# A merged attention and delta-rule loop: scores of rounded products one unit ahead, another order of query tiles

### What does this kernel compute?

```python
def window_attend(q, qpos, k, v, kpos):
    ...
    s = jnp.einsum('bqghd,bkgd->bghqk', qg, k) * B_SCALE
    d = qpos[:, None] - kpos[None, :]
    mask = (d >= 0) & (d < WINDOW) & (kpos[None, :] >= 0)      # WINDOW = 512
    p = masked_softmax(s, mask)
    return jnp.einsum('bghqk,bkgd->bqghd', p, v).reshape(B_, Q, B_HEADS, B_DH)

def nsa_mixer(q, kv_new, gates, hist, win_buf, pos0):
    ...
    o_cmp, imp = nsa_compressed(q, qpos, full[:, :, 0], full[:, :, 1])   # keys averaged over 32 positions
    idx = nsa_select_blocks(imp, qpos, Tk)
    o_sel = nsa_selected(q, qpos, full[:, :, 2], full[:, :, 3], idx)     # causal attention on chosen blocks
    ...
    o = gates[..., 0:1] * o_cmp + gates[..., 1:2] * o_sel + gates[..., 2:3] * o_win
```

### What does the change do?

The query tiles come in the order 0, 7, 1, 6, 2, 5, 3, 4. Selected and averaged and window scores are each two products of rounded float32 (`F32R`) with 128 rows instead of one float32 product with 64 rows: the first has the rounded queries on both halves, against the rounded keys and what rounding left of them; the second has what rounding left of the queries. The key tiles are made once, ahead of the loop, the query tiles in every unit. Both scores of a unit are issued during the unit before. The output of a pair lies in the bank through which the weights are transposed, so all products with the values come after the last transpose of the pair, and the next pair's first transpose comes after the eviction.

```diff
-    ORDER = tuple(range(TT))
+    ORDER = (0, 7, 1, 6, 2, 5, 3, 4)
...
-        O = s_win[:, 672:672 + P]
+        O = r.ps[:, 4, 0:P]
...
+            def score(dst, g, keys):
+
+                pe.matmul(dst, QQ[g][:, 0, :], keys, start=True, stop=False)
+                return pe.matmul(dst, QQ[g][:, 1, :], keys, start=False, stop=True)
...
             def scores_sel(i, j):
...
-                    mm = pe.matmul(s_sel[:, s:e], QS[rows, pos % 2, :], r.H[rows, K_SEL, s:e], start=True, stop=True)
+                    mm = score(s_sel[:, s:e], g, KSEL[g][:, s:e])
...
             def scores_win(i, j):
...
-                pe.wait_ge(o_kept, i * TT + (j // 2 + 1))
...
-                    pe.matmul(s_win[:, s:e], QS[rows, pos % 2, :], r.H[rows, K_WIN, lo + s:lo + e], start=True,
-                              stop=True)
...
+                    score(s_win[:, s:e], g, KWIN[g][:, lo + s:lo + e])
+                score(s_win[:, 640:672], g, KCMP[g][:]).then_inc(win_scored, 1)
...
             def turn_sel(i, j, n):
...
+                if n == 0:
+                    pe.wait_ge(o_kept, i * TT + (j // 2 + 1))
...
             def values_sel(i, j):
...
-                pe.wait_ge(kept, i * GT + (first[j] + len(sel_groups(t)) + 1))
+                pe.wait_ge(kept, i * GT + (first[j + 1] + 1))
...
@@ TensorE, order of a unit
-                        scores_win(i, j)
+                        scores_sel(i, j + 1)
                         turn_sel(i, j, 0)
                         delta(c, step(3 * u + 1 - u % 2))
                         turn_sel(i, j, 1)
                         pages_mean(c, u)
-                        scores_sel(i, j + 1)
+                        scores_win(i, j + 1)
                         if u % 2:
+                            turn_win(i, j, 0)
                             delta(c, step(3 * u + 1))
-                            turn_win(i, j, 0)
+                            turn_win(i, j, 1)
+                            pages_turn(c, u)
                             values_sel(i, j)
-                            turn_win(i, j, 1)
+                            values_win(i, j)
                             delta(c, step(3 * u + 2))
-                            pages_turn(c, u)
-                            values_win(i, j)
                             pages_score(c, u)
...
@@ ScalarE, ahead of the loop and order of a unit
+            def round_q(i, j):
...
+                for rows in (other, own_):
+                    mm = act.activation(QQ[g][rows, 0, :], raw_q(i, pos, own_), ACT.Copy, scale=0.125)
+                mm.then_inc(q_rounded, 1)
...
+                act.copy(tile0[0:64, :], r.H[0:64, raw, 0:T]).then_inc(k_rounded, 1)
+                act.copy(high[64:128, :], r.H[64:128, raw, 0:T]).then_inc(k_rounded, 1)
...
+                act.wait_ge(k_lowered, 2 * n + 2)
+                act.copy(tile1[64:128, :], r.H[64:128, raw, 0:T]).then_inc(k_ready, 1)
...
+                        exp_win(i, j)
                         if u % 2 == 0:
                             delta(c, step(3 * u))
                         keep_sel(i, j, 0)
-                        exp_win(i, j)
+                        round_q(i, j)
                         if u > 1:
                             delta(c, step(3 * u + 1 - u % 2))
                         keep_sel(i, j, 1)
+                        exp_sel(i, j + 1)
...
+                        keep_win(i, j, 0)
                         if u % 2:
                             delta(c, step(3 * u + 1))
-                        keep_win(i, j, 0)
...
-                        exp_sel(i, j + 1)
                         keep_win(i, j, 1)
...
@@ VectorE, ahead of the loop and order of a unit
+            def lower_q(i, j):
...
+                v.scalar_tensor_tensor(out=QQ[g][own_, 1, :], in0=raw_q(i, pos, own_), scalar=0.125,
+                                       in1=QQ[g][own_, 0, :].bitcast(F32), op0=ALU.mult,
+                                       op1=ALU.subtract).then_inc(q_ready, 1)
...
+                v.tensor_tensor(tile0[64:128, :], r.H[0:64, raw, 0:T], tile0[0:64, :].bitcast(F32),
+                                ALU.subtract).then_inc(k_lowered, 1)
...
+                v.tensor_tensor(tile1[0:64, :], r.H[64:128, raw, 0:T], high[64:128, :].bitcast(F32),
+                                ALU.subtract).then_inc(k_lowered, 1)
...
-                        if j and j % 2 == 0:
-                            evict(i, j - 1)
                         if u % 2 == 0 and u:
                             scores_kept(c, u - 1)
                         if u % 2 == 0:
                             delta(c, step(3 * u))
-                        max_win(i, j)
+                        max_sel(i, j + 1)
                         if u > 1:
                             delta(c, step(3 * u + 1 - u % 2))
                         weigh_win(i, j)
                         if u == 1:
                             delta(c, 2)
+                        lower_q(i, j)
                         pages_kept(c, u)
-                        max_sel(i, j + 1)
+                        max_win(i, j + 1)
...
                         weigh_sel(i, j + 1)
                         if j % 2:
-                            fetch_after(i, j)
+                            fetch(i, (j - 1) // 2 + 2)
+                            evict(i, j)
...
-                evict(i, NU - 1)
```

More of the change, by code:

```diff
@@ L1392, in even_core_phase @@
         kcb, vcbT, vcb = sb("kcb", [P, 32]), sb("vcbT", [P, 32]), sb("vcb", [32, P])
-        QS = sb("q", [P, 2, P])
         gates = sb("gates", [P, 2, 2, 3])
@@ L1407, in even_core_phase @@
         A32, D32, DT32, PS32 = [room(4, 32) for _ in range(4)]
+        key_tile = lambda name, at_: nc.alloc_sbuf_tensor_at("ec_" + name, [P, T], F32R, offset=r.h_base + at_ * N * 4)
+        q_tiles = lambda name, offset: nc.alloc_sbuf_tensor_at("ec_" + name, [P, 2, P], F32R, offset=offset)
+        KSEL = [key_tile("ksel0", SMALL), key_tile("ksel1", K_SEL)]
+        KWIN = [sb("kwin0", [P, T], F32R), key_tile("kwin1", K_WIN)]
+        am = room(8 * P)
+        sel_high = nc.alloc_sbuf_tensor_at("ec_sel_high", [P, T], F32R, offset=r.x_base + (at[0] - 8 * P) * 4)
+        QQ = [q_tiles("q0", r.x_base + at[0] * 4), q_tiles("q1", r.h_base + (V_WIN * N + 6 * P) * 4)]
+        room(2 * P)
+        KCMP = [nc.alloc_sbuf_tensor_at(f"ec_kcmp{g}", [P, 32], F32R, offset=r.x_base + (at[0] + 32 * g) * 4)
+                for g in range(2)]
+        room(64)
         decay_mask, pool32, ng = sb("decay_mask", [P, P]), sb("pool32", [P, 32]), sb("ng", [P, 1])
@@ L1411, in even_core_phase @@
         Q32 = sb("q32", [P, NS, 32])
[L1412 to L1415, removed]
+        SQ = sb("sq", [P, 8, P])
+        RN, win_high = ctx.enter_context(twin(nc, "ec_rn", [P, 8, P]))
+        win_high = win_high[:].rearrange("p h n -> p (h n)")
+        QT, KTd, VT, GB, BB, DL, DLB, EG, QG, QK, KE, S = [
+            sb(n, [P, 4, P]) for n in ("qt", "kt", "vt", "gb", "bb", "dl", "dlb", "eg", "qg", "qk", "kd", "s")]
         AM = am.rearrange("p (u h n) -> p u h n", u=2, h=4)
@@ L1419, in even_core_phase @@
         AT, Dm, DT, PS, KBG, RO = BB, QT, KTd, DLB, VT, GB
-        WT, VN, OS = SQ[:, 0:4, :], RN[:, 0:4, :], RN[:, 4:8, :]
+        WT, VB, VN, OS = SQ[:, 0:4, :], SQ[:, 4:8, :], RN[:, 0:4, :], RN[:, 4:8, :]
         tk, e4, bg = sb("tk", [P, 12]), sb("e4", [P, 8]), sb("bg", [P, 4])
@@ L1446, in even_core_phase @@
         shifted = nc.alloc_semaphore("es_shifted")
+        k_rounded, k_lowered, k_ready, kc_rounded, kc_ready, q_rounded = [nc.alloc_semaphore("ec_" + s) for s in (
+            "k_rounded", "k_lowered", "k_ready", "kc_rounded", "kc_ready", "q_rounded")]
         cleared, ordered, a32_ready = [nc.alloc_semaphore("ed_" + s) for s in ("cleared", "ordered", "a32_ready")]
@@ L1473, in d_bank, with raw_q @@
             return 6 if lv % 2 else 7
+        def raw_q(i, pos, rows):
+            t = ORDER[pos % TT]
+            return flat[rows, bass.ds(i * N + (pos // TT * N + Q_B * N + t * P), P)]
         def spans(t):
@@ L1582, in _ @@
         def _(pe):
+            def score(dst, g, keys):
+                pe.matmul(dst, QQ[g][:, 0, :], keys, start=True, stop=False)
+                return pe.matmul(dst, QQ[g][:, 1, :], keys, start=False, stop=True)
             def scores_sel(i, j):
                 t, g = UNITS[j]
-                rows, pos = slice(64 * g, 64 * g + 64), j // 2
                 lo, hi = spans(t)
-                pe.wait_ge(q_ready, i * TT + (pos + 1))
+                pe.wait_ge(q_ready, i * NU + (j + 1))
                 pe.wait_ge(sel_exped, i * NU + (j + 1))
@@ L1595, in scores_win @@
                 t, g = UNITS[j]
-                rows, pos = slice(64 * g, 64 * g + 64), j // 2
                 lo, hi = spans(t)
+                pe.wait_ge(q_ready, i * NU + (j + 1))
                 pe.wait_ge(win_exped, i * NU + (j + 1))
-                pe.wait_ge(o_kept, i * TT + (j // 2 + 1))
                 for s in range(0, hi - lo, 512):
```

(73 more changed lines are left out.)

### What does the profiler show before the change?

The page is one execution under the profiler, slowest core; times in us unless marked ns, Lnnn a source line. Parts: engine busy times, 40 slices in busy tenths (PEclk is TensorE's granted clock), DMA queues, the critical chain, the costliest instruction groups (busy, mean ns, idle before and its releaser), DMA issues. The chain is left out here.

```text
span 3434.0 us, 60729 instructions
## 1 busy us (share of the span) xinstructions
PE 3197.2 (93%) x24452; PEld 2914.9 (85%) x24452; DVE 1254.9 (37%) x2496; ACT 689.4 (20%) x1455; POOL 992.3 (29%) x643
## 2 busy tenths in 40 slices
PE   7999698989888689999999999999789999999998
PEld 7999456566656589999998998998679999998998
DVE  6721666666666325000004217112874200004023
ACT  1000444444444213000001103000431200001011
POOL 2543111111110152233223342331463322332332
PEclk9999899999989699999999999999899999999999
DMA  4121333333332840111111112111340111111112
GB/s 139 43 49 32 117 107 93 105 92 105 98 104 73 273 148 25 51 60 61 61 37 51 43 49 76 55 43 38 99 148 19 50 45 41 49 49 42 48 46 76
DMA packets 328883, 252.18 MB, mean 73 GB/s; under 512 B 28624, under 2 KB 322393, under 8 KB 326932
## 3 DMA queue, kind: packets, MB, share of 16 engines
q1 hardware_dynamic: 327308, 238.57, 23.5%
q10 hardware_dynamic: 720, 8.55, 0.6%
q0 software_dynamic: 640, 2.10, 0.2%
HBM read 224.55 MB, written 45.66 MB: 79 GB/s over the span
## 5 line engine op out<-in xcount | busy, mean ns | idle before, releaser
L582 PE MATMUL ps<-X_rounded,c_w_hi 128*128 128x344 f32 x2712 | 873.4, 322 | 8.5 <-DVE c_xla L943 7.9
L584 PE MATMUL ps<-X_rounded,c_w_rounded 128*128 128x344 f32 x2712 | 868.9, 320 | 0.0
L583 PE MATMUL ps<-c_xla,c_w_hi 128*128 128x344 f32 x2112 | 674.5, 319 | 0.0
L527 POOL CAST c_w_hi<-c_w 128x1024 fp32r<-128x1024 f32 (+1 forms) x145 | 165.6, 1142 | 1261.2 <-DMA c_w<-in_w_ffn_gate 687.3
L582 PEld LDWEIGHTS ps<-X_rounded,c_w_hi 128*128 128x128 f32 x2712 | 510.3, 188 | 11.0 <-issue 8.9
L584 PEld LDWEIGHTS ps<-X_rounded,c_w_rounded 128*128 128x128 f32 x2712 | 509.8, 188 | 0.0
L583 PEld LDWEIGHTS ps<-c_xla,c_w_hi 128*128 128x128 f32 x2112 | 398.2, 189 | 0.6
L529 POOL TENSOR_TENSOR c_w_rounded<-c_w,c_w_hi 128x1024 fp32r<-128x1024 f32 (+1 forms) x145 | 387.4, 2672 | 11.6
L582 PE MATMUL ps<-c_f_hi,c_w_hi 128*128 128x344 f32 x1056 | 340.2, 322 | 15.7 <-DVE c_f_lo L1009 15.7
L584 PE MATMUL ps<-c_f_hi,c_w_rounded 128*128 128x344 f32 x1056 | 338.4, 320 | 0.0
L583 PE MATMUL ps<-c_f_lo,c_w_hi 128*128 128x344 f32 x1056 | 336.7, 319 | 0.0
(11 more groups left out here) (521 smaller groups left out, 5154.8 us busy)
## 6 DMA issues: line engine op xcount, KB each, us to landing
X<-in_cache_nsa_kv SPq DMA_DIRECT2D x256, 192.0 KB, 2.4
c_w<-in_w_ffn_gate SPq DMA_DIRECT2D x44, 512.0 KB, 3.7
c_w<-in_w_ffn_up SPq DMA_DIRECT2D x44, 512.0 KB, 3.8
c_w<-in_w_ffn_down SPq DMA_DIRECT2D x32, 704.0 KB, 4.7
v_packed<-in_cache_nsa_kv SPq DMA_DIRECT2D x256, 64.0 KB, 2.4
in_even_w<-in_w_in_even SPq DMA_DIRECT2D x52, 256.0 KB, 3.1
c_w<-in_w_in_odd SPq DMA_DIRECT2D x50, 256.0 KB, 3.2
x_spilled<-H ACTq DMA_DIRECT2D x2, 4128.0 KB, 13.5
```

The lines of the kernel that those rows point to most:

```text
L527: pool.tensor_copy(whi, wraw).then_inc(w_split, 1)
L582: pe.matmul(dst, whi, xhi, start=first, stop=False)
L583: pe.matmul(dst, whi, xlo, start=False, stop=False)
L584: return pe.matmul(dst, wlo, xhi, start=False, stop=last)
```

### How long did it take before?

| | |
|---|---|
| median of 3 runs | 3441.36 us (3440.97 to 3452.08) |
| profiled execution | 3435.76 us, span 3434.0 us |
| TensorE busy in the span | 3197.2 us (93%) |
| VectorE, ScalarE, GpSimd busy | 37%, 20%, 29% |
| mean granted TensorE clock | 0.956 |
| first and last start of a selected score | 386.8 us, 1100.7 us |

### What happened to the run time?

Change in run time: -1.0%.

| | before | after |
|---|---|---|
| median | 3444.69 us (4 runs, 3440.97 to 3452.08) | 3409.74 us (4 runs, 3404.97 to 3410.20) |
| ratio | | 0.9899, 95% interval 0.9878 to 0.9920 |
| profiled execution, span | 3435.76 us, 3434.0 us | 3409.55 us, 3407.8 us |
| mean granted TensorE clock, whole span | 0.956 | 0.955 |

What follows compares the result with a forecast made beforehand. The prediction took TensorE's work and the waits ahead of it to bound the merged loop. Its terms, -52 - 18 - 10 + 8 + 8 = -64 us, took 3,441 to about 3,375 us, range 3,335 to 3,418.

Steps and rivals of the forecast that it cites:

- 16 us of added costs: Around and in the merged loop: serial key rounding beforehand, 8 us; per-unit rounding on ScalarE and transposes waiting for eviction, 8 us.
- TensorE sets the time in the merged loop: Merged loop, about 387 to 1,110 us: TensorE, busy 69 and 74 us in 80 us stretches, sets the end.
- the term of 52 us for the rounding: Scores in the loop: two rounded products cost 66 us instead of 118 us for full float32, freeing about 52 us.
- Waits taken back, 18 us: Transposes in the loop: scores issued earlier give softmax weights longer to arrive, recovering 18 of 27.6 us of TensorE waits.
- The order, 10 us for the light half: Light half of each pass: alternating short and long query tiles evens it out, where clock was 0.89 against 1.00; saves 10 us.
- Rounding of the keys ahead of the loop, 8 us: Before the loop: key rounding adds a serial stretch on ScalarE and VectorE, estimated at 8 us.
- The shared bank, 8 us: In the loop: values share the transposes' bank, so a transpose waits for eviction; 8 us, counted together with per-unit rounding.
- The way to slower that was named: Loop pairs: delta steps and shared bank set the pace, emptier TensorE gets a lower clock; 3,490 us, chance of slower 0.08.

### Why the prediction had the direction right and the gain at twice its size

It forecast 3,441 to 3,375 us; the kernel went to 3,410 us, 1.0% less, inside the range at its slow end, with about half of the gain.

The main cause of the measured outcome: the rounded scores, the deeper loop and the mixed order made TensorE's work in the merged loop shorter, and about half of that was given back as waiting. Its busy time in the loop fell from 647.9 to 576.2 us, its idle time rose from 72.0 to 107.8 us, and the loop went from 719.9 to 684.0 us. Taken one after the other, the mixed order alone brought 10 us, the deeper loop, still with full products, 9 us, and the rounded products 15.5 us. The forecast had 10 us for the order, 2 us for the deeper loop (18 us of waits less 16 us of added costs) and 52 us for the products, 64 us in all: the miss lies in the last term.

- **The step that failed** is that TensorE sets the time in the merged loop and its work lies on the path that sets the end, and with it the term of 52 us for the rounding, taken off the time in full. The work was priced nearly right: with one full product put back for each score, busy time times granted clock in the loop was 582 us against 536 us, some 46 us. Its worth was not: that kernel was 15.5 us slower (uncertain by some 9 us), its loop 9.7 us longer. In its loop TensorE was busy 30.1 us longer, at a clock of 0.96 against 0.93, and idle 20.4 us less; so of the 46 us some 16 went into the lower clock and 20 into waits. TensorE's work is still worth something: with the second rounded product left out too, the time fell by another 23 us by the medians, though the one traced loop shows 9.3 us. Between the full product and the first rounded one alone, 83 us of work were worth 38 us.
- **Waits taken back, 18 us:** nearly right for the deeper loop by itself, and undone by the rest of the change. The three waits for softmax weights, forecast to shrink from 27.6 us, were 42.5 us with the mixed order alone, 27.0 us with the deeper loop added, and 42.3 us with the rounded products, with which TensorE reaches the transposes sooner. VectorE and ScalarE were not quicker: their busy times rose from 452.9 to 463.4 and from 321.4 to 361.4 us. The deeper loop also brought new waits, as 13.4 us for the window exponential.
- **The order, 10 us for the light half:** right for the order alone, which made the kernel before 10 us faster; put back to rising order, the changed kernel was 17 us slower. The reason given, the lower clock of the light half, is the larger part: of the 14.5 us by which the loop grew 9.1 were busy time. It evened the halves, at clocks of 0.90 and 0.92 in the first pass instead of 0.86 and 0.96 with the rising order.
- **Rounding of the keys ahead of the loop, 8 us:** near; that stretch grew from 8.2 to 14.8 us.
- **The shared bank, 8 us:** near in size, but not by the wait that was named. No transpose waits for the eviction in the trace; the products with the values waited 7.1 us for the last copy out of the bank. Moving the eviction back to the next pair changed nothing (ratio to before 0.9905 against 0.9899). Another bank for the output was not tried, so the cost of sharing is read, not measured.

The way to slower that was named, in which the delta steps set the pace and an emptier TensorE gets a lower clock, was seen in part: it took back part of the saving, not more than the saving.

Which wait sets the pace in the rest of the loop is not settled. In the first units of a chunk the delta rule does: with the decay exponentials moved behind the window exponential, a wait of 13.4 us of TensorE vanished and 12.6 us appeared at the next transposes, with the same time (0.9898 against 0.9899), and in the timelines VectorE's weighting there ends with GpSimd's two products that follow those exponentials. For the 22.1 us at the selected weights no run isolates the cause.

### What carries over to other kernels?

A busy share of 90% on one engine does not say that the engine's work is worth its length: put the saved work back alone and see what the time does, in both directions. Before moving a wait out of an engine's queue, look at what the next wait in the same unit depends on; if it hangs on the same step of another chain, it can take over the whole amount, as 12.6 of 13.4 us here. Spreading long and short units paid 10 us in the old loop and 17 us in the new one; the two are not clearly different, as each is uncertain by 5 to 10 us.

### What did the runs show of the hardware?

- VectorE was held up while GpSimd multiplied. A weighting of 128x32 elements on VectorE took 0.29 to 0.30 us in all 48 instances that met no GpSimd instruction. In the eight behind the decay steps it took 1.24 to 1.26 us while GpSimd multiplied two tiles of 128x512, and ended 0.04 us behind the product (in one chunk at 664.32 and 664.27 us). A weighting of 384 columns that met the first of GpSimd's products took 1.53 instead of 0.51 us. Not every meeting does this: weightings of 640 columns that began ahead of a GpSimd product kept their 0.61 us. The Trainium skill (Advanced Engine Details and Errata, "GPSIMD Details") says that GpSimd shares a read and a write interface with VectorE and conflicts with VectorE's instructions in a 2-port mode or with two SBUF inputs; the trace agrees as to the conflict, and does not show the mode.
- The granted clock in the loop fell as work was taken from the scores, with the same program around them: 0.96 with full products (87% busy), 0.93 with two rounded ones (84%), 0.91 with one (81%), as means of the two levels, 2.4 and 1.2 GHz. So work taken from TensorE lost part of its worth as clock: some 46 us at full clock were 30 us of busy time. The busy share does not give the clock by itself: in its first eighth the loop of the kernel before was 87% busy too, at 0.85.
